# Attention: key tiles scored and weighed in batches of four instead of two, with other work on VectorE

**Trace summary.** One profiled execution on the slowest core, in us unless ns is written; L12 is line 12 of the kernel. 1 busy time (PEld: TensorE's weight loads), 2 busy tenths in 40 slices (PEclk: granted clock), 3 DMA queues, 4 the chain that ended last, 5 costly groups with the idle time before them and its releaser, 6 DMA issues. The chain is left out here.

```text
span 2263.2 us, 33013 instructions
## 1 busy us (share of the span) xinstructions
PE 2051.0 (91%) x10379; PEld 962.5 (43%) x10380; DVE 1296.4 (57%) x1202; ACT 802.9 (35%) x962; POOL 385.5 (17%) x335
## 2 busy tenths in 40 slices
PE   3999999989979999999997999728999999999992
PEld 1555454434433333333332455424454544445441
DVE  4874434400059999999998534383444444565750
ACT  2552322211144455545543312223232332443530
POOL 1000200000026413442252000031121211111110
PEclk8999999999989999999999999858999999999996
DMA  8322312141164144413430233237564665588755
GB/s 297 96 84 75 89 56 75 58 139 47 51 166 111 50 95 105 113 46 88 95 112 1 104 128 122 111 103 242 168 185 142 195 184 167 171 275 278 245 143 176
DMA packets 133953, 293.33 MB, mean 130 GB/s; under 512 B 10536, under 2 KB 43312, under 8 KB 133616
## 3 DMA queue, kind: packets, MB, share of 16 engines
q1 hardware_dynamic: 115008, 238.91, 32.6%
q0 software_dynamic: 12048, 43.26, 8.4%
q10 hardware_dynamic: 6816, 10.10, 1.2%
HBM read 228.54 MB, written 72.09 MB: 133 GB/s over the span
## 5 line engine op out<-in xcount | busy, mean ns | idle before, releaser
L1062 DVE TENSOR_TENSOR den<-den,prob 128x1024 f32<-128x1024 f32 (+3 forms) x288 | 364.6, 1266 | 28.8 <-ACT prob L1024 3.0
L1024 ACT ACTIVATE prob<-ring 128x1024 f32<-128x1024 f32 (+1 forms) x320 | 273.4, 895 | 238.5 <-PE ring L957 174.2
L971 PE MATMUL ops<-prob,v 128*64 128x512 f32 (+3 forms) x1280 | 271.1, 544 | 4.1 <-DMA v<-s_v 3.1
L1655 ACT ACTIVATE act_g<-gps 128x512 f32<-128x512 f32 x40 | 23.9, 598 | 421.9 <-PE gps L1604 421.9
L1573 POOL DMA_INDIRECT s_sum<-ys,idx_to x39 | 62.6, 1604 | 531.3 <-DVE ys L1710 436.8
L971 PEld LDWEIGHTS ops<-prob,v 128*64 128x64 f32 x1280 | 77.9, 136 | 135.6 <-issue 89.9
L1059 DVE COPY den<-prob 128x1024 f32<-128x1024 f32 x32 | 23.1, 721 | 180.5 <-ACT prob L1024 178.5
L912 POOL TENSOR_TENSOR ada_sum<-ada_rows,cond 128x512 f32<-128x512 f32 x8 | 11.6, 1447 | 668.2 <-DMA ada_rows<-in_ada_w_dram 388.9
L457 PE MATMUL acc<-w_hi,u_hi 128*128 128x512 f16 x512 | 124.6, 388 | 0.0
L953 PE MATMUL ring<-t_lo,t_hi 128*128 128x512 f16 (+3 forms) x320 | 113.0, 356 | 10.6 <-PEq L87 10.6
L457 PE MATMUL acc<-w_lo,u_hi 128*128 128x512 f16 x512 | 121.8, 381 | 0.0
(11 more groups left out here) (298 smaller groups left out, 3631.9 us busy)
## 6 DMA issues: line engine op xcount, KB each, us to landing
gate_stage<-in_moe_w_gate_dram SPq DMA_DIRECT2D x16, 2048.0 KB, 8.9
up_stage<-in_moe_w_up_dram SPq DMA_DIRECT2D x16, 2048.0 KB, 14.1
down_stage<-in_moe_w_down_dram SPq DMA_DIRECT2D x16, 2048.0 KB, 7.7
ada_rows<-in_ada_w_dram SPq DMA_DIRECT2D x64, 256.0 KB, 2.9
w_stage<-in_fox_w_in_dram SPq DMA_DIRECT2D x12, 1024.0 KB, 7.8
vt<-in_x_dram SPq DMA_DIRECT2D x16, 512.0 KB, 4.2
s_v<-vt ACTq DMA_DIRECT2D x32, 256.0 KB, 2.0
v<-s_v SPq DMA_DIRECT2D x8, 1024.0 KB, 12.4
```

The lines of the kernel that those rows point to most:

```text
L971: mm = nc.tensor.matmul(ops[c % 2][rows, w0:CH], v[sl][:, j, rows], prob[i % NPROB][:, a, w0:CH], start=(j == 0), stop=(i == last_of[c]), ...
L1024: nc.scalar.activation(prob[n % NPROB][:, :, w0:CH], ring[r % NRING][:, :, w0:CH], ACT.Exp).then_inc(exp_done, 1)
L1062: nc.vector.tensor_tensor(d, d, pr, ALU.add).then_inc(den_step, 1)
```

**Timings so far.**

| what | value |
|---|---|
| time, median of 3 runs | 2267.48 us (2265.68 to 2269.8) |
| the profiled execution: its own time | 2265.31 us |
| the profiled execution: its span | 2263.2 us |
| PE busy, whole span | 2051.0 us (91%) |
| DVE busy, whole span | 1296.4 us (57%) |
| ACT busy, whole span | 802.9 us (35%) |
| DVE adds into `den` (L1062) | 288, 364.6 us |
| exponentials (L1024) | 320, 273.4 us |
| weighing matmuls (L971) | 1280, 271.1 us |

**Reference program.**

```python
def block(i, qi, ci):
    s = jnp.einsum('bhqd,bhkd->bhqk', qi, k).astype(jnp.float32) * scale
    s = s + ci[..., None] - cum[:, :, None, :]
    qpos = i * Q_BLOCK + jnp.arange(Q_BLOCK)
    p, _ = masked_softmax(s, kpos[None, :] <= qpos[:, None])
    return jnp.einsum('bhqk,bhkd->bhqd', p.astype(v.dtype), v)
```

**Patch.** PE now scores four steps and then weighs the four before them. The first tile of a chunk is no longer copied to `den`: the second step adds the first and the second tile into it (only in the first chunk of a pair is a copy of 128 columns left). The high half of the result is made by ACT and no longer by DVE, and the low half on DVE comes later, nine steps after the chunk's last. The first pair's modulation product moves from step 25 to step 37.

```diff
+        BATCH = 4
         LAG = 4
+        HIGH = LAG + 5
-        mod_after = {pair * PER + 25: pair for pair in range(PAIRS)}
+        mod_after = {pair * PER + (25 if pair else 37): pair for pair in range(PAIRS)}
...
-                for i in range(0, NS + 2, 2):
+                for i in range(0, NS + BATCH, BATCH):
                     if i < NS:
-                        scores(i)
-                        scores(i + 1)
-                    for n in (i - 2, i - 1):
+                        for n in range(i, i + BATCH):
+                            scores(n)
+                    for n in range(i - BATCH, i):
                         if n >= 0:
                             weigh(n)
-                    for n in (i - 2, i - 1):
+                    for n in range(i - BATCH, i):
                         if n in den_after:
                             denominators(den_after[n])
...
+                def high_part(c):
+                    act.wait_ge(o_ready, FROM + c + 1)
+                    nc.scalar.activation(o_hi[:, c // QC, c % QC * CH:(c % QC + 1) * CH], o_raw[:, c % 2], ACT.Copy).then_inc(oh_ready, 1)
...
-                            act.wait_ge(den_step, FROM + n - NPROB + 1)
+                            act.wait_ge(den_step, FROM + n - NPROB + (2 if steps[n - NPROB][2] == 0 else 1))
                         nc.scalar.activation(prob[n % NPROB][:, :, w0:CH], ring[r % NRING][:, :, w0:CH], ACT.Exp).then_inc(exp_done, 1)
-                        if n >= 2 and n - 2 == last_of[chunk_of[n - 2]]:
-                            evict(chunk_of[n - 2])
+                        if n >= BATCH and n - BATCH == last_of[chunk_of[n - BATCH]]:
+                            evict(chunk_of[n - BATCH])
+                        if n in high_after:
+                            high_part(high_after[n])
...
-                    dve.wait_ge(o_ready, FROM + c + 1)
+
+                def low_part(c):
+                    pair, qc = c // QC, c % QC
                     oh, ol = o_hi[:, pair, qc * CH:(qc + 1) * CH], o_lo[:, pair, qc * CH:(qc + 1) * CH]
-                    nc.vector.tensor_copy(oh, o_raw[:, c % 2]).then_inc(oh_ready, 1)
                     dve.wait_ge(oh_ready, FROM + c + 1)
...
-                        nc.vector.tensor_copy(d, pr).then_inc(den_step, 1)
+                        if qc == 0:
+                            nc.vector.tensor_copy(den[c % 2][:, :, 0:P], prob[i % NPROB][:, :, 0:P]).then_inc(den_step, 1)
+                    elif j == 1:
+                        pr0 = prob[(i - 1) % NPROB][:, :, w0:CH]
+                        nc.vector.tensor_tensor(d, pr0, pr, ALU.add).then_inc(den_step, 1 if qc == 0 else 2)
                     else:
```

More of the change, by code:

```diff
@@ L832, in attend @@
         LAG = 4
+        HIGH = LAG + 5
         den_after = {min(last_of[c] + LAG, NS - 1): c for c in range(NC - 1)}
-        mod_after = {pair * PER + 25: pair for pair in range(PAIRS)}
+        mod_after = {pair * PER + (25 if pair else 37): pair for pair in range(PAIRS)}
         items, slot_of = [], {}
-        for i in range(0, NS + 2, 2):
+        for i in range(0, NS + BATCH, BATCH):
             if i < NS:
-                items += [("score", i), ("score", i + 1)]
-            for n in (i - 2, i - 1):
+                items += [("score", i + n) for n in range(BATCH)]
+            for n in range(i - BATCH, i):
                 if n in den_after:
@@ L1010, in evict @@
                     if c >= 2:
-                        act.wait_ge(oh_ready, FROM + c - 1)
                         act.wait_ge(ol_ready, FROM + c - 1)
                     nc.scalar.activation(o_raw[:, c % 2], ops[c % 2][:, :], ACT.Copy).then_inc(o_out, 1)
-                evicted = 0
+                def high_part(c):
+                    act.wait_ge(o_ready, FROM + c + 1)
+                    nc.scalar.activation(o_hi[:, c // QC, c % QC * CH:(c % QC + 1) * CH], o_raw[:, c % 2], ACT.Copy).then_inc(oh_ready, 1)
+                high_after = {last_of[c] + HIGH: c for c in range(NC - 1)}
                 for r, (kind, n) in enumerate(items):
@@ L1033, in _ @@
                         nc.scalar.activation(inv[:, :], ring[r % NRING][:, 0, :], ACT.Copy).then_inc(den_out, 1)
+                high_part(NC - 1)
             @block.vector
@@ L1050, in _ @@
                 divide_after = {last_of[c] + LAG + 2: c for c in range(NC - 1)}
+                low_after = {last_of[c] + HIGH: c for c in range(NC - 1)}
                 for i, (pair, qc, j) in enumerate(steps):
@@ L1064, in _ @@
                         divide(divide_after[i])
+                    if i in low_after:
+                        low_part(low_after[i])
                     if i - 2 in mod_after:
@@ L1071, in _ @@
                 divide(NC - 1)
+                low_part(NC - 1)
                 dve.wait_ge(ol_ready, FROM + NC)
```

**Outcome.** Slower: a run takes 1.7% more time than it did.

| what | before | after |
|---|---|---|
| time, median of 4 runs each | 2267.62 us | 2306.2 us (2302.04 to 2313.36) |
| ratio, 95% interval | | 1.0173 (1.0145 to 1.0201) |
| the profiled execution: its own time, its span | 2265.31, 2263.2 us | 2304.55, 2302.5 us |
| weighing matmuls, first start to last start | 640.3 to 1230.4 us: 590.1 us | 638.6 to 1268.4 us: 629.8 us |

The account below looks back on a forecast made before the run. PE was taken to set the pace most of the time, with DVE holding it up near chunk ends. The terms -20 - 8 + 5 = -23 us gave 2244 us, 8 times in 10 between 2230 and 2262.

Parts of the forecast that it names:

- Fewer switches between scoring and weighing: PE in the attention stage: 81 batches instead of 161, about 80 x 0.25 = 20 us leaves the bounding engine.
- 40 us less on VectorE: DVE in the attention stage: 32 copies and 32 casts go, about 40 us, counted as 8 us of time.
- Longer hand-offs at the chunks' ends: Chunk ends: DVE waits before its reciprocal, ACT holds 3 to 4 us before the high half; about 5 us for 32 chunks.
- The way to the other side: ACT's hold passes some 1.5 us to PE every chunk; 48 us against 28 saved, 2287 us; slower given 0.10.
- A wait at the chunk's end before: Kernel before: the sum over `den` waits 0.91 us for the last add, cited as DVE holding up PE.

**Why the prediction was wrong.**

The forecast was 2244 us, 23 us faster; measured were 2306.2 us, 38.6 us slower. The main cause is the batch of four itself, with a `prob` ring, three ring slots and a set of hand-offs made for batches of two. The batch alone, put into the kernel before, cost 50.6 us (2319.12 us); the whole change with batches of two again took 2247.4 us, 21 us faster than before. Point by point:

- **Fewer switches between scoring and weighing save 20 us on TensorE.** The size of a switch was read right, though the working slips: sixteen starts at the 0.22 us that it names make 3.52 us and not 3.47, which would leave 16 us of the 20. The trace answers without that step. In the kernel before, a batch of 16 matmuls took 3.72 us (1180.01 to 1183.73 us), so two took 7.44; in the changed kernel one batch of 32, free of waits, took 7.18 (start us, duration us, instruction):

```profile
1161.94 0.39 PE L955 MATMUL ring<-t_lo,t_hi 128*128 128x512 f16 x1
...
1165.54 3.65 PE L973 MATMUL ops<-prob,v 128*64 128x512 f32 x16
1169.12 0.70 PE L991 MATMUL ring<-ada_sum,ones 128*128 128x512 f32 x1
```

That is 0.26 us for a pair of switches, and 80 fewer of them are 21 us. But PE's idle time in the stage rose from 22 to 67 us, more than twice what was saved, and most of the saving itself went to a lower clock, as the last point tells.

- **40 us less on VectorE is worth about 8 us.** The work left as forecast: 552.7 to 510.7 us busy in the stage. Its worth was read too low. With batches of two it brought, with the work given to ScalarE, 21 us (16 us in the stage), and PE's idle time fell from 22 to 10 us.

- **Longer hand-offs at the chunks' ends cost about 5 us.** This is the step that failed. Against the kernel with batches of two and all the rest of the change, the changed kernel's PE idled 57 us more in the stage (67.0 against 9.9 us). The term weighed one wait, ScalarE's hold before the high half, against PE's four weighed steps, and left out two things. First, the `prob` ring: with four scored ahead of four weighed, the third and fourth exponentials of a batch write the buffers of the batch before, which PE starts to weigh only after its fourth scoring. The exponentials waited 37.4 us for that weighing, against 3.5 us before. They also waited 56.3 us for VectorE's adds; before it was 59.6 us, but with batches of two and the rest of the change it was 16.3 us, and with the batch of four alone 161.0 us. With eight buffers (and the second buffer of `v` given up for them) the stage fell from 629.8 to 609.0 us, of which a control with six buffers and the same loads left out explains 3 us at most. Second, what VectorE asks of TensorE: it asked for the reciprocal's input, the modulation product and the freed `den` after as many steps as before, but PE now delivers them behind four scored and four weighed steps. VectorE stood still 96.6 us for them, against 8.1 us with batches of two. With the reciprocal and the modulation product asked for two and three steps later, the high and the low half made six steps later, and nothing left out, the kernel took 2277.67 us, 28.5 us less.

- **The way to the other side: ScalarE's hold passes 1.5 us a chunk to PE, 2287 us.** The outcome came out on that side, the hold was there, 133.1 us in 31 waits, and PE's waits stood where this point put them, before one of three ring slots. But the hold wasn't the main cause, and that its 48 us is near to PE's 45 us of new idle time is luck: with the batch of four alone, where ScalarE makes no high half, PE idled 71 us. With the high and low half made four steps later the hold vanished and the time fell by 3 us (2302.85 us), within the noise; PE's idle time fell by 12 us, 9 of which went to a lower clock, and ScalarE waited 99.1 us for VectorE's adds instead of 56.3. The hold was for the most part where a late VectorE first showed.

- **A wait at the chunk's end before, 0.91 us.** The prediction took it for PE's time. It is the idle time of the weight load; the weighing matmuls before it ran until 1187.52 us, and the sum over `den` started at 1187.54.

- **Not in the sum: TensorE's clock.** In the stage the granted clock was at its lower level for 20.0 us before, 8.7 us with batches of two and the rest of the change, and 37.5 us in the changed kernel (mean 0.98, 0.99 and 0.97). The two last have nearly the same busy time on PE in the stage, 562.7 us (changed) and 564.1 us (batches of two), though one switches half as often. PE was busy for 36.8 of the 37.5 us and for 3.4 of the 8.7. Counting half of these as lost to the clock, an estimate, leaves 544 us of work at full clock with batches of four and 562 with batches of two. So the switches did save about 18 us, and the lower clock, which came each time behind waits of PE, took about 17 of them back. Against batches of two, more idle time (57 us) and more lost to the clock (17 us) are together some 74 us where the term on hand-offs had 5.

With eight buffers and the later asks together the stage took 592.3 us, so the two recoveries add up in part (37.5 us of 55.9). The remaining 18.4 us against batches of two stay open. So does the part of the three ring slots: every wait of PE in the changed kernel stood before one, and another number of slots wasn't tried.

The Trainium skill, Perfetto Trace Analysis, section Optimization Strategy, says that the same gap coming back on the engine that should be saturated can mean that memory for the next tile is short. The traces agree in part: the gap was PE's wait for exponentials, 67.0 us, and two more buffers took 17.6 us from the stage; they don't account for the rest.

**What to carry to other kernels.**

A batch size, the depth of the ring between the stages and the number of steps after which another engine asks for a product belong together: whoever changes one must recount the others, step by step, in the order in which each engine meets them. Here going from two to four saved about 18 us of switches and still made the kernel before 50.6 us slower, with every instruction the same. And a long wait in front of an instruction doesn't price that instruction: move it by itself and see whether the wait goes away or shows up elsewhere, as most of 133 us did here for a gain of 3.

**What the runs showed of the hardware.**

TensorE can pay for a wait twice. In the kernel in which VectorE asks later (six `prob` buffers), ScalarE stood 4.40 us before it could overwrite `o_raw`, PE stood 4.50 us for the exponential behind it, and came back with matmuls 0.43 us apart instead of 0.22 (start us, duration us, instruction, idle before it):

```profile
1115.99 0.38 PE L955 MATMUL ring<-t_lo,t_hi 128*128 128x512 f16 x1
1116.21 0.38 PE L959 MATMUL ring<-t_lo,t_hi 70*128 70x512 f16 x1
1121.09 0.61 PE L955 MATMUL ring<-t_lo,t_hi 128*128 128x512 f16 x1 [4.50 <-ACT prob L1029]
1121.49 0.63 PE L959 MATMUL ring<-t_lo,t_hi 70*128 70x512 f16 x1
1121.92 0.63 PE L955 MATMUL ring<-t_lo,t_hi 128*128 128x512 f16 x1
```

The granted clock of three stretches around it (stretch, its length, busy us and instructions of PE, PEld, DVE, ACT and POOL, granted clock, DMA share, GB/s):

```profile
1109.00:1115.00 6.00, 5.39 (x30) 2.28 (x31) 5.69 (x5) 4.71 (x6) 0.00 (x0) 1.00 0.96 250
1121.10:1129.00 7.90, 7.90 (x24) 2.23 (x24) 5.38 (x5) 3.42 (x4) 0.00 (x0) 0.61 0.00 0
1130.00:1136.00 6.00, 6.00 (x39) 2.73 (x38) 5.64 (x4) 2.90 (x5) 0.00 (x0) 1.00 0.00 0
```

After the wait the clock was at its lower level, 1.2 GHz, for most of 7.9 us (0.61 is a mean of 0.5 and 1.0), and the wait cost about 3 us more (7.9 x 0.39). The Trainium skill, TensorE: Matmul & The Clock Gate, section What's actually happening, says that the clock takes only two levels, 1.2 and 2.4 GHz; the distances of 0.43 and 0.22 us between starts agree. Not every wait did this: in the attention stage of the changed kernel PE stood still for over 0.5 us 41 times, and the clock fell 10 times. Over most of the stage the changed kernel was granted 0.96 or 0.97 where the kernel with batches of two was granted 1.00.
